# The first tile and its weights come in as float32 and are cast on the engines: a rebuilt opening of a conformer step

**Profiler page.** How to read it: one execution, slowest core, us unless ns; L and a number is a source line. 1 busy time by engine, 2 the same in 40 slices (tenths; PEclk the granted TensorE clock), 3 DMA queues, 4 the chain that set the end, 5 groups by cost and what they waited for, 6 DMA issues and landing times.

```text
span 2488.3 us, 40504 instructions; the slowest of 8 cores (2479.7 to 2488.3 us)
## 1 busy us (share of the span) xinstructions
PE 2444.3 (98%) x12140; PEld 1136.1 (46%) x12140; DVE 1975.1 (79%) x3267; ACT 1137.2 (46%) x1742; POOL 1290.3 (52%) x980
## 2 busy tenths in 40 slices
PE   8899999999999999999999999999999999999998
PEld 3345444444444444444444444444444444444453
DVE  5877797887969788796978879788897978889713
ACT  2553461634626264462625437263552625346270
POOL 5764283663917357281644828265381735638160
PEclk9999999999999999999999999999999999999999
DMA  9779599744747465474745547474564746545452
GB/s 180 188 146 204 168 223 258 220 171 171 219 144 233 151 209 179 170 220 153 228 153 182 200 161 229 152 221 163 174 206 149 241 153 207 180 161 199 143 178 103
DMA packets 78823, 459.66 MB, mean 185 GB/s; under 512 B 10865, under 2 KB 13169, under 8 KB 31761
## 3 DMA queue, kind: packets, MB, share of 16 engines
q1 hardware_dynamic: 61378, 380.42, 44.9%
q0 software_dynamic: 17232, 76.65, 14.9%
HBM read 446.33 MB, written 55.82 MB: 202 GB/s over the span
## 4 chain that ended last, share of the span: by engine, by line
PE 93%; DMA 3%; POOL 1%; issue 1%; DVE 1%; ACT 1%; DVEq 0%; ACTq 0%; POOLq 0%; SPq 0%
PE bank L444 33%; PE bank L462 33%; PE bank L313 13%; PE bank L407 8%; PE bank L494 2%; DMA sb_wring<-wblk 2%; PE bank L422 1%; DMA sb_wring<-wscr 1%; PE bank L352 1%; PE bank L477 1%; DMA wscr<-sb_wring 1%; POOL sb_acc L1422 0%; PE bank L340 0%; POOL sb_xrt L1506 0%; POOL sb_xrt L1504 0%
## 5 line engine op out<-in xcount | busy, mean ns | idle before, releaser
L996 DVE SCALAR_TENSOR_TENSOR bank<-sb_vext,sb_params,bank 128x512 f32<-128x512 f32 x1740 | 1154.4, 750 | 0.0
L444 PE MATMUL bank<-sb_hT,sb_wring 128*128 128x512 bf16 x3904 | 847.7, 379 | 1.2 <-DMA sb_wring<-wblk 1.2
L462 PE MATMUL bank<-sb_wring,sb_rb 128*128 128x512 bf16 x3808 | 827.9, 379 | 4.3 <-DMA sb_wring<-wscr 4.3
L444 PEld LDWEIGHTS bank<-sb_hT,sb_wring 128*128 128x128 bf16 x3904 | 381.9, 98 | 461.9 <-issue 3.9
L462 PEld LDWEIGHTS bank<-sb_wring,sb_rb 128*128 128x128 bf16 x3808 | 372.1, 98 | 452.6 <-issue 5.2
L1483 POOL TENSOR_TENSOR sb_stat<-sb_stat,sb_mhalf 128x1 f32<-128x1 f32 (+1 forms) x65 | 37.8, 581 | 745.7 <-DVE sb_stat L1208 745.7
L802 ACT ACTIVATE sb_rtmp<-bank 128x512 f32<-128x512 f32 (+1 forms) x525 | 307.3, 585 | 207.5 <-PE bank L444 203.7
L812 ACT ACTIVATE sb_rb<-sb_rtmp 128x512 bf16<-128x512 f32 (+1 forms) x524 | 325.0, 620 | 48.5 <-ACT sb_rtmp L802 0.7
L313 PE MATMUL bank<-sb_xT,sb_wring 128*128 128x512 bf16 x1440 | 326.4, 382 | 0.0
L704 ACT ACTIVATE sb_tmp<-sb_acc 128x512 f32<-128x512 f32 x64 | 38.2, 621 | 568.3 <-DVE sb_acc L1001 567.7
L1195 DVE TENSOR_TENSOR sb_xrt<-bank,sb_xrt 128x512 f32<-128x512 f32 x128 | 88.1, 688 | 260.3 <-PE bank L462 247.9
(11 more groups left out here) (168 smaller groups left out, 1967.4 us busy)
## 6 DMA issues: line engine op xcount, KB each, us to landing
sb_wring<-wscr SPq DMA_DIRECT2D x305, 1024.0 KB, 4.9
sb_xrt<-xp SPq DMA_DIRECT2D x64, 512.0 KB, 12.3
yp<-sb_xrt POOLq DMA_DIRECT2D x60, 512.0 KB, 5.3
sb_wring<-wblk POOLq DMA_DIRECT2D x21, 1024.0 KB, 16.9
wscr<-sb_wring SPq DMA_DIRECT2D x18, 1024.0 KB, 13.9
sb_xT<-xpt POOLq DMA_DIRECT2D x15, 1024.0 KB, 13.7
sb_xrt<-wblk POOLq DMA_DIRECT2D x4, 1024.0 KB, 15.0
wscr<-sb_xrt SPq DMA_DIRECT2D x3, 1024.0 KB, 8.6
```

The costliest lines, as they stand in the source:

```text
L444: mm = pe.e.matmul(out, w[:, k, i * 128:(i + 1) * 128], HT(t)[:, k, 0:T], start=k == 0, stop=k == 7)
L462: mm = pe.e.matmul(o[0:n, :], rb[:, m, c * 128:(c + 1) * 128], w[:, k, :], start=qd == 0 and k == 0, stop=qd == 3 and k == 7)
L996: dve.e.scalar_tensor_tensor(out=o[:], in0=src, scalar=wk, in1=o[:], op0=ALU.mult, op1=ALU.add).then_inc(s_tap.h, s_tap.tick((t, c, k)))
```

**Starting point.**

- time, median of 3 (us): 2493.64 (2489.13 to 2867.85)
- profiled execution (us): 2489.36
- span of its slowest core (us): 2488.3
- TensorE busy: 98%
- VectorE busy: 79%
- ScalarE busy: 46%
- GpSimd busy: 52%
- chain that ended last: TensorE 93%, DMA 3%

**Reference program.**

```python
z = x @ w_in + b_in                      # columns: pool input u, conv value a, conv gate g
v = a * sigmoid(g)                       # GLU
conv = silu(layer_norm(depthwise_conv(v_ext, 31 taps) + conv_b))       # over channels
pool = ((window means 2/4/8/16 of u_ext) - u) @ w_pool * pool_scale
h = layer_norm(alpha * x + concat(pool, conv) @ w_out + b_out)
y = layer_norm(alpha * h + relu(h @ w_up)**2 @ w_down)
# outputs: y of both kinds of stream and their last 15 rows of u, last 30 rows of v
```

**Modification.** Tile 0 and the blocks 0, 1 and 2 are loaded as float32 on SyncE's queue into memory that is free at the start (row buffers, two ring buffers, the extended buffers of u and v), in halves, and cast to bfloat16 by ScalarE and VectorE (tile 0, first half of block 0) or ScalarE and GpSimd (the other halves). Block 0 is laid out in two halves on the host. The parameter rows go straight to their buffers, and their matmuls stand behind block 0 (row 4), ahead of block 1 (rows 0, 1) and amid the output projection (rows 2, 3). All 31 diagonal matmuls come behind block 2, and the fold stands after 16 of them. ScalarE takes 1/std of the convolution's LayerNorm ahead of tile 1's first two gates, and VectorE does that LayerNorm ahead of them and of the 16 frames' convolution.

```diff
 def pe_program():
-    for i in (4, 0):
-        pe_rows(i)
     pe_inproj_first()
+    pe_rows(4)
     pe_inproj(0, 0, ("f", 0), (2, 3))
     pe_inproj("s", 0, ("f", 0))
-    for i in (1, 2, 3):
+    for i in (0, 1):
         pe_rows(i)
-    pe_conv_first(range(0, 7))
     pe_inproj(0, 1, ("f", 1))
     pe_inproj("s", 1, ("f", 1))
-    pe_conv_first(range(7, 12))
     pe_inproj(0, 2, ("f", 2))
     pe_inproj("s", 2, ("f", 2))
-    pe_conv_first(range(12, 22))
+    pe_conv_first(range(0, 16))
     pe_fold()
-    pe_conv_first(range(22, KC))
+    pe_conv_first(range(16, KC))
...
+def cast_part(b, h, q):
+    w = ring[b].rearrange("p (a n) -> p a n", a=8)
+    if b == 0:
+        return w[:, 4 * q:4 * q + 4, 256 * h:256 * h + 256], blk_in[0][h].rearrange("p (a n) -> p a n", a=8)[:, 4 * q:4 * q + 4, :]
+    lo = 2048 * h + 1024 * q
+    return ring[b][:, lo:lo + 1024], blk_in[b][h][:, 1024 * q:1024 * q + 1024]
+def act_cast_x(h):
+    act.wait_ge(s_x0[h], 0)
+    act.e.copy(out=hT[:, 4 * h:4 * h + 2, :], in_=x0_in[h].rearrange("p a (b n) -> p (a b) n", b=2)[:, 0:2, :]).then_inc(s_cx.h, s_cx.tick(h))
...
 def act_program():
-    for i, f in ((4, 1.0 / ALPHA), (0, ALPHA)):
-        act_row(i, f)
+    act_loads()
+    act_cast_block(0, 0)
+    act_cast_x(0)
+    act_cast_x(1)
     act_glu(0, 0)
+    act_cast_block(0, 1)
+    act_row(4, 1.0 / ALPHA)
+    act_cast_block(1, 0)
     act_glu(0, 1)
+    act_cast_block(1, 1)
...
     act_mean_sq(0)
+    act_rstd_conv(0)
     act_glu(1, 0)
     act_glu(1, 1)
-    act_rstd_conv(0)
...
 def dve_program():
     dve_consts()
+    dve_cast_block(0, 0)
+    dve_cast_x(0)
+    dve_cast_x(1)
     taps = dve_taps_first()
     dve_glu(0, 0)
...
     dve_sums(0)
-    dve_conv_sample(0)
-    dve_var(0)
+    dve_conv_ln(0)
     dve_glu(1, 0)
     dve_glu(1, 1)
-    for c in range(4):
-        dve_sub(0, c)
-    for c in range(4):
-        dve_norm(0, c)
+    dve_conv_sample(0)
     dve_conv_sample(1)
...
 def pool_program():
-    pool_open()
     pool_xT("s")
-    pool_cast(("f", 1))
-    pool_cast(("f", 2))
     pool_zero()
+    for k in range(KC):
+        pool_diag(k)
     pool_hist()
-    for k in range(10):
-        pool_diag(k)
+    pool_cast_block(0, 1)
+    pool_cast_block(1, 0)
+    pool_cast_block(1, 1)
+    pool_cast_block(2, 0)
+    pool_cast_block(2, 1)
     pool_xT(1)
     pool_cast((0, 3))
     pool_cast((0, 4))
...
 def sp_program():
     sp_load(s_par, params[:], params_in)
...
+    sp_load(s_f32[0], blk_in[0][0], bl[0, :, 0, :])
+    for h in range(2):
+        sp_load(s_x0[h], flat(x0_in[h]), xd[:, h, :])
+    sp_load(s_f32[1], blk_in[0][1], bl[0, :, 1, :])
+    for b in (1, 2):
+        for h in range(2):
+            sp_load(s_f32[2 * b + h], blk_in[b][h], bl[b, :, h, :])
```

More of the change, by code:

```diff
@@ L195, in emit @@
         ts = acc[:, 1, 0:8 * TS].rearrange("p (a n) -> p a n", a=8)
-        rowsrc = xrt[0:1, 3:8, :]
-        onerow = lnq[0:1, 0:128]
+        flat = lambda x: x.rearrange("p a n -> p (a n)")
+        x0_in = [xrt[:, 4:6, :], xrt[:, 6:8, :]]
+        blk_in = {0: [flat(xrt[:, 0:2, :]), flat(xrt[:, 2:4, :])], 1: [wring[3][:].bitcast(F32), wring[4][:].bitcast(F32)],
+                  2: [flat(uext[:])[:, 0:2048], flat(vext[:])[:, 0:2048]]}
+        onerow = fs[0:1, 0:128]
         xrb = xrt[:].rearrange("p a n -> p (a n)").bitcast(BF16)
@@ L204, in emit @@
         s_scr = [ev(f"scr{k}", 16) for k in range(NSLOT)]
-        s_xT0, s_xT1, s_xT, s_xTs = ev("xT_first", 16), ev("xT_first2", 16), ev("xT_in", 16), ev("xTs_in", 16)
-        s_left = ev("block0_left", 16)
+        s_x0 = [ev(f"x_first{h}", 16) for h in range(2)]
+        s_f32 = [ev(f"blocks_first{h}", 16) for h in range(6)]
+        s_xT, s_xTs = ev("xT_in", 16), ev("xTs_in", 16)
         s_wu = [ev(f"wout_upper{h}", 16) for h in range(2)]
@@ L223, in emit @@
         s_relu, s_rb, s_xn = ev("relu_done"), ev("rb_done"), ev("y_norm")
+        s_cx, s_cba = ev("x_first_act"), ev("block_act")
+        s_dp = ev("half_bias")
+        s_cxd, s_cbd = ev("x_first_dve"), ev("block_dve")
         s_set, s_v, s_tap, s_acc, s_var, s_a1, s_a2 = (ev(x) for x in ("consts", "v_done", "tap", "conv_acc", "conv_var", "conv_sub", "conv_norm"))
@@ L228, in emit @@
         s_hTd, s_y1, s_bn2, s_v2, s_m2 = (ev(x) for x in ("hT_dve", "y_sum", "bn2", "var2", "nmean2"))
-        s_dg, s_pa = ev("diag"), ev("tap_sum")
+        s_dg, s_pa, s_cbp = ev("diag"), ev("tap_sum"), ev("block_pool")
         s_zero, s_win, s_d, s_x1, s_rs1, s_rs2, s_h, s_y = (ev(x) for x in ("zeroed", "window", "d_done", "x_bias", "rstd1", "rstd2", "h_done", "y_done"))
@@ L288, in wait_free, with wait_x0, wait_first @@
                     eng.wait_ge(s_scr[slot[e]], prev[e])
+        def wait_x0(eng, h):
+            eng.wait_ge(s_cx, h)
+            eng.wait_ge(s_cxd, h)
+        def wait_first(eng, b, h):
+            eng.wait_ge(s_cba, (b, h))
+            if (b, h) == (0, 0):
+                eng.wait_ge(s_cbd, (b, h))
+            else:
+                eng.wait_ge(s_cbp, (b, h))
+        def cast_part(b, h, q):
[4 more added lines that the diff above has]
+            return ring[b][:, lo:lo + 1024], blk_in[b][h][:, 1024 * q:1024 * q + 1024]
         def wait_block(e):
-            if is_cast(e):
+            if e[0] == "f":
+                wait_first(pe, e[1], 0)
+                wait_first(pe, e[1], 1)
+            elif is_cast(e):
                 pe.wait_ge(s_cast[slot[e]], e)
@@ L302, in pe_inproj @@
             if t == 0:
-                pe.wait_ge(s_xT1, 0)
+                wait_x0(pe, 1)
             else:
@@ L322, in pe_inproj_first @@
                     pe.wait_ge(*freed)
-            pe.wait_ge(s_left, 0)
-            for part, s_x in ((0, s_xT0), (4, s_xT1)):
-                pe.wait_ge(s_x, 0)
+            wait_first(pe, 0, 0)
+            for part in (0, 4):
+                wait_x0(pe, part // 4)
                 for j in range(2):
@@ L334, in pe_rows @@
             pe.wait_ge(s_set, "onerow")
-            pe.wait_ge(s_row, 0)
+            pe.wait_ge(s_row, 3)
             for h in range(2):
@@ L339, in pe_rows @@
                     pe.wait_ge(*freed)
-                pe.e.matmul(o[:], onerow, rowsrc[:, i, h * 512:(h + 1) * 512], start=True, stop=True).then_inc(s_sp.h, s_sp.tick((i, h)))
+                pe.e.matmul(o[:], onerow, rows[i][0:1, h * 512:(h + 1) * 512], start=True, stop=True).then_inc(s_sp.h, s_sp.tick((i, h)))
         def pe_conv_first(ks):
@@ L552, in pe_program @@
             pe_wout(0, (0, 3), (0, 4), (1, 2, 3))
+            for i in (2, 3):
+                pe_rows(i)
             pe_wout("s", (0, 3), (0, 4))
@@ L660, in act_glu @@
             tmp_of[t, c] = (th, ah)
-            act.wait_ge(s_set, "dpar")
+            act.wait_ge(s_dp, 0)
             act.wait_ge(s_in, (t, b, j))
@@ L671, in act_uhist @@
             act.wait_ge(s_u, (t - 1, 3))
+            if t == 1:
+                act.wait_ge(s_cbp, (2, 0))
             if t > 1:
@@ L682, in act_vhist @@
                 act.wait_ge(s_v, (0, 3))
+                act.wait_ge(s_cbp, (2, 1))
             act.e.copy(out=vext[:, :, 0:CH], in_=V(t - 1)[:, :, TT:TT + CH]).then_inc(s_vh.h, s_vh.tick(t))
@@ L704, in act_prep, with act_loads, act_cast_block @@
             act.e.activation(out=tmps[c][:, 0:T], in_=A(t)[:, c, 0:T], func=AF.Square).then_inc(s_cq.h, s_cq.tick((t, c)))
+        def act_loads():
+            act.e.dma_start(out=identf[:], in_=ident_in).then_inc(s_id.h, s_id.tick(0))
+            for i in (4, 0, 1, 2, 3):
+                act.e.dma_start(out=rows[i][0:1, :], in_=rows_in[i:i + 1, :]).then_inc(s_row.h, s_row.tick(i))
+            act.e.dma_start(out=rtmp[0][:, 4 * PH:4 * PH + 4 * CH], in_=sc_in).then_inc(s_hv.h, s_hv.tick(0))
+            act.e.dma_start(out=rtmp[0][:, 0:4 * PH], in_=sp_in).then_inc(s_hu.h, s_hu.tick(0))
+            act.e.dma_start(out=rcnt[:], in_=rcnt_in).then_inc(s_rc.h, s_rc.tick(0))
+            act.wait_ge(s_par, 0)
+            act.e.activation(out=dpar[:], in_=params[:, P_BIN + 4:P_BIN + 12], func=AF.Identity, bias=0.0, scale=0.5).then_inc(s_dp.h, s_dp.tick(0))
+        def act_cast_x(h):
+            act.wait_ge(s_x0[h], 0)
+            act.e.copy(out=hT[:, 4 * h:4 * h + 2, :], in_=x0_in[h].rearrange("p a (b n) -> p (a b) n", b=2)[:, 0:2, :]).then_inc(s_cx.h, s_cx.tick(h))
+        def act_cast_block(b, h):
+            out, in_ = cast_part(b, h, 0)
+            act.wait_ge(s_f32[2 * b + h], 0)
+            act.e.copy(out=out, in_=in_).then_inc(s_cba.h, s_cba.tick((b, h)))
         def act_prod(k):
@@ L730, in act_fold @@
         def act_fold(h, g):
+            act.wait_ge(s_cbp, (1, h))
             act.wait_ge(s_fo, (h, g))
@@ L842, in act_program @@
         def act_program():
-            for i, f in ((4, 1.0 / ALPHA), (0, ALPHA)):
-                act_row(i, f)
+            act_loads()
+            act_cast_block(0, 0)
+            act_cast_x(0)
+            act_cast_x(1)
             act_glu(0, 0)
```

(71 more changed lines are left out.)

**Predicted.** It took TensorE, busy 98% of the span, as the bound, the gain being how much earlier tile 0's feed-forward begins. 3, 3 and 5 us less 1 us made 10 us off 2489.4: about 2479 us, range 2469 to 2490.

**Effect.** The kernel now needs 1.0% more time.

| first comparison | before | after |
|---|---|---|
| time, median of 5 (us) | 2492.1 (2489.13 to 2867.85) | 2519.43 (2515.17 to 2891.62) |
| profiled execution (us) | 2489.36 | 2518.51 |
| span by core (us) | 2479.7 to 2488.3 | 2481.9 to 2517.5 |
| ratio, after to before | | 1.0104 [1.0073, 1.0136] |

What follows compares the result with a forecast made beforehand.

Steps and rivals of the forecast that it cites:

- VectorE's taps start 3 us earlier: Opening: the first gate's 3.1 MB of float32 land at 13 to 16 us, so taps start near 21 us, 3 us earlier.
- the strongest way to the other side: Opening loads: at only 165 GB/s, 3.1 MB land at 21 us and 8.4 MB at 53 us; time about 2496 us.
- TensorE finishes the projection and the diagonals 8 us earlier: Opening on TensorE: all three blocks there at 32 to 39 us, so tile 0's projection and diagonals end about 8 us earlier.
- 3 us from idle stretches, then 5 us in the LayerNorm: VectorE: 3 us won from TensorE's 8 us in its idle stretches; LayerNorm about 5 us without the 2.2 us product and two gates.
- Less 1 us for casts and late rows: Opening: 1 us taken off the gain for extra casts and row work that now falls into the output projection.

Runs made afterwards that it cites:

- run 10: Not a run's label: part of "It cost a run 10 to 25 us", which gives what the stretch at 0.8125 of TensorE's clock cost.

**Why the prediction was wrong.**

It forecast 2479 us, 10 us less, and 2519.43 us was measured.

**Main cause of the measured outcome: a stretch at 0.81 of TensorE's clock, which also strikes the kernel before.** The prediction had no term for it. In the profiled execution four of eight cores were granted 0.8125 of the clock from 147 to 308 us; 161 us at that clock lack 30 us of work, and the slowest core ended at 2517.5 us while cores that kept their clock ended at 2481.9 to 2488.6 us. All three executions compared had such cores, and, by their times, none of the kernel before. Run again beside the kernel before, the unaltered change had it in one of eight runs against three of thirteen (ratio 0.9996, 0.9973 to 1.0018), and on another chip in none of eight against seven of ten (0.9959, 0.9936 to 0.9983). Runs without it tie: 2494.6 us for the change, 2494.0 and 2494.75 us for the kernel before. So 1.0104 is best read as a tie that caught the stretch on one side only. Whether the change makes it likelier on the chip of the first comparison can't be told. What sets the stretch off stays open: moving the two late rows into the kernel before let the clock fall to half and rise again at the same place, and eight of nine runs had no stretch.

The Trainium skill (TensorE: Matmul & The Clock Gate, "Seeing it yourself") names a third level of the clock, 13/16, to which a current limiter takes a whole die and at which it holds it while the load lasts. The level agrees: 13/16 is 0.8125. The extent does not: pairs of cores had it, two of the four on a die, and it ended after 161 us in the midst of dense matmuls.

**"VectorE's taps start 3 us earlier": about half of that.** First tap at 21.9 us against 23.6 on core 0. The rate was no obstacle, so the strongest way to the other side, float32 at only 165 GB/s, did not come about either: 324 GB/s were moved from 10 to 20 us. But tile 0's last half landed at 17.8 us on core 3, past the 13 to 16 us forecast, when about 178 GB/s x 10 us + 324 GB/s x 7.8 us = 4.3 MB had been moved, not 3.1: other loads, later halves it seems, moved alongside, and the sum counted them as waiting their turn.

**"TensorE finishes the projection and the diagonals 8 us earlier": the step that was wrong in kind.** Projection of tile 0 was done 12.8 us earlier, but the diagonals only 3.0 us. The forecast took it that TensorE would be done earlier because the blocks were there earlier. But TensorE was not waiting for blocks: before, on core 0, it stood idle for only 1.4 us between 16.2 and 86.0 us (3.3 us on the slowest core), so its own work set the pace, and what an earlier load could win was its earlier start (14.5 against 16.2 us). The row matmuls and diagonals taken from ahead of block 1 are the same work in another place: 31 diagonals and the fold now take 34 us in one run behind block 2 (48.9 to 83.0 us), and only 19 diagonals, the fold and small waits stood there before (61 to 86 us).

**"3 us from idle stretches, then 5 us in the LayerNorm": off the path.** VectorE's sums ended 1.65 us earlier in all (92.15 against 93.80 us). The LayerNorm's multiplication did begin 7.65 us earlier (97.36 against 105.01 us), but TensorE was busy with tile 1's projection until 104.7 us anyway, did a quarter of the output projection, and then waited for the 16 frames' statistics, which stand ahead of the other three quarters: 114.90 us against 114.83. The 16 frames' product was moved behind the LayerNorm, not away. And a term stood at nothing: the change also moves two of GpSimd's row additions from before 56 us to about 99 us, and one of VectorE's four multiplications stood there for 5.24 us in place of 0.69 until both were done, so that the four took 7.05 us, not 3.0. With the old order of the LayerNorm put back a gate met the additions instead (5.58 us), and the feed-forward began at 147.0 us against 148.0 to 149.2 us in three profiles of the change; with the new order added to the kernel before that has the late rows, at 146.2 against 145.3 us. Neither difference is clear of what two profiles of one kernel differ by, but neither shows a gain of 5 us.

**"Less 1 us for casts and late rows": too little.** In the profile of the change without the stretch, on core 0, the rows amid the output projection take 5.07 us and that projection's own matmuls lose 2.6 us, most of it at half clock behind the rows (5.58 us in place of 3.62 for the 16 frames); 3.6 us of that is met by waits that vanish. So the feed-forward began 4.1 us later on that core; in the mean of eight cores it began 2.7 us later in that profile and 2.9 us in the first one of the change. Putting the two late rows back ahead of block 1 made it worse by another 3.7 us (151.9 us), and runs without the stretch then took 2498.3 us against 2492.85 us of the kernel before, so the late place is the better one.

Why then a tie and not 3 us lost? Cores that kept their clock took 1.9 and 2.9 us more with the change in the last two comparisons (2489.1 against 2487.3, 2488.8 against 2485.9 us in the mean): most of the 3 us arrives at the end of the cores. The time is that of the slowest of eight cores, and that one ended only 0.6 and 0.8 us later in the mean of the runs without the stretch: the cores of one such run lay 8 us apart with the change and 12 to 14 us before. Why they lie closer is not shown, and 0.8 us is less than runs of one kernel differ by.

**What to carry to other kernels.**

When work is moved off the front of a path, look for the place where it lands and sum up to the next wait that all of it must pass, here the statistics of 16 frames that no part of the change brought forward. Look also at what the moved work then runs beside on other engines. On eight cores, look at the clock of each core before a difference of one per cent is believed, and repeat the comparison: here three gave 1.010, 1.000 and 0.996 for the same two programs.

**What the runs showed of the hardware.**

- A pair of cores can be granted 0.8125 of TensorE's clock for 161 us at the start of the dense matmuls and then return to 1.00 with TensorE still busy (49.4 of the next 50 us). It cost a run 10 to 25 us, and came in none to seven of ten runs of one and the same kernel, by chip or time.
- Behind 5.07 us of one-row float32 matmuls the granted clock was at half (1.2 GHz) for most of the next 16 matmuls (0.64 in the mean from 133 to 138.5 us), which took 5.58 us, 3.62 us at full clock. It fell so on seven of eight cores in the first profile of the change, not on all.
- VectorE's 128x512 operations with two inputs in SBUF took as little as 0.69 us, but 5.24 us (or, in another order, 5.58 us) where one met two of GpSimd's 128x1024 additions in a row, 2.4 us each: it ended only behind the second. The mean of such a group, 1.8 to 1.9 us, is the time of no operation. The Trainium skill (SBUF — State Buffer, "SBUF: two separate sides") says that such a VectorE operation and a GpSimd one that reads SBUF exclude each other for a whole instruction; the traces agree.
